# Norm weights of rotated tiles: from GpSimd to VectorE in the rotary projections

### What does this kernel compute?

```python
def rms_norm(x, g):
    xf = x.astype(jnp.float32)
    y = xf * lax.rsqrt(jnp.mean(xf * xf, axis=-1, keepdims=True) + EPS)
    return (y * g.astype(jnp.float32)).astype(x.dtype)

def axial_rope(x, row, col):
    ...
    x1, x2 = xf[..., : d // 2], xf[..., d // 2:]
    return jnp.concatenate([x1 * cos - x2 * sin, x2 * cos + x1 * sin], axis=-1).astype(x.dtype)

        # in each layer; group A has 16 heads of 32 in q and k, group B 8 heads of 64
        qa = axial_rope(rms_norm(qa.reshape(b, s, A_HEADS, 2, A_DK), diff_q_norm[l]), row, col)
        ka = axial_rope(rms_norm(ka.reshape(b, s, A_HEADS, 2, A_DK), diff_k_norm[l]), row, col)
        ka_c = rms_norm(ka_c.reshape(b, n_ctx, A_HEADS, 2, A_DK), diff_k_norm[l])
...
        qb = axial_rope(rms_norm(qb.reshape(b, s, B_HEADS, HEAD_DIM), gqa_q_norm[l]), row, col)
        kb = axial_rope(rms_norm(kb.reshape(b, s, B_KV_HEADS, HEAD_DIM), gqa_k_norm[l]), row, col)
```

### Which lines change?

For rotated tiles VectorE multiplies `nrm` by the gains in place, one product for q's heads and one for k's, after waiting for its own normalised tile; `normed` is signalled by the last of them. GpSimd's gain products for these tiles go, with the wait behind them; in their place it waits for its own preceding tile. Tiles that are not rotated keep their gain on GpSimd.

```diff
+    def gains_of(spec, t):
+        h0, h1 = span(spec, t)
+        return [q for q in spec["gain"] if h0 <= q[1] and q[2] <= h1]
...
-                dve.tensor_tensor(nrm[:, m % 2, 0:w].rearrange("p (h d) -> p h d", d=d),
-                                  ps[:, banks[n % len(banks)], 0:w].rearrange("p (h d) -> p h d", d=d),
-                                  spread(e, [P, nh, d], 2), ALU.mult).then_inc(*S["normed"].inc())
+                y = nrm[:, m % 2, 0:w].rearrange("p (h d) -> p h d", d=d)
+                ins = dve.tensor_tensor(y, ps[:, banks[n % len(banks)], 0:w].rearrange("p (h d) -> p h d", d=d),
+                                        spread(e, [P, nh, d], 2), ALU.mult)
+                if spec["rope"] is not None and t < XT:
+                    step(ins)
+                    for gain, a, b in gains_of(spec, t):
+                        ins = dve.tensor_tensor(y[:, a - h0:b - h0, :], y[:, a - h0:b - h0, :], spread(gain, [P, b - a, d], 1), ALU.mult)
+                ins.then_inc(*S["normed"].inc())
...
-                for gain, a, b in gains:
-                    ins = pool.tensor_tensor(x[:, a - h0:b - h0, :], x[:, a - h0:b - h0, :], spread(gain, [P, b - a, d], 1), ALU.mult)
-                step(ins)
                 cos, sin = (r[:, t, :] for r in spec["rope"])
+                if m:
+                    pool.wait_ge(*S["rotated"](m))
```

More of the change, by code:

```diff
@@ L856, in _ @@
                 x = nrm[:, m % 2, 0:w].rearrange("p (h d) -> p h d", d=d)
-                gains = [q for q in spec["gain"] if h0 <= q[1] and q[2] <= h1]
+                gains = gains_of(spec, t)
                 if spec["rope"] is None or t >= XT:
```

### What did one profiled run look like?

One profiled execution on the slowest core, in us unless ns is written; L12 is line 12 of the kernel. 1 busy time (PEld: TensorE's weight loads), 2 busy tenths in 40 slices (PEclk: granted clock), 3 DMA queues, 4 the chain that ended last, 5 costly groups with the idle time before them and its releaser, 6 DMA issues. The chain is left out here.

```text
span 4017.3 us, 50134 instructions
## 1 busy us (share of the span) xinstructions
PE 3770.7 (94%) x19076; PEld 2309.3 (57%) x19076; DVE 2022.4 (50%) x4153; ACT 1262.2 (31%) x2391; POOL 646.7 (16%) x823
## 2 busy tenths in 40 slices
PE   5999998999999999989999999999978999999998
PEld 3655556765744655467657446555555587448743
DVE  3377455632633377556425320764365444664465
ACT  3245324522622255345325121663322211001100
POOL 2400140011001300410100010003032001430033
PEclk8999999999999999989999999999999999999999
DMA  4101231001012101100010211000001222542244
GB/s 181 45 17 40 95 126 53 1 17 63 8 66 74 45 20 37 53 32 2 17 69 32 69 58 42 22 1 21 22 22 42 95 84 105 182 174 84 86 171 151
DMA packets 108940, 253.62 MB, mean 63 GB/s; under 512 B 5200, under 2 KB 33872, under 8 KB 108320
## 3 DMA queue, kind: packets, MB, share of 16 engines
q1 hardware_dynamic: 102624, 230.28, 16.3%
q10 hardware_dynamic: 4816, 14.16, 0.9%
q0 software_dynamic: 1264, 5.97, 0.4%
HBM read 223.14 MB, written 27.26 MB: 62 GB/s over the span
## 5 line engine op out<-in xcount | busy, mean ns | idle before, releaser
L679 PE MATMUL ps<-ring,hT 128*128 128x384 f32 (+3 forms) x2176 | 680.2, 470 | 14.2 <-PEq L270 6.1
L679 PEld LDWEIGHTS ps<-ring,hT 128*128 128x128 f32 x2176 | 390.7, 195 | 263.9 <-issue 139.9
L1094 DVE TENSOR_REDUCE stat_a<-ps 128x1 f32<-128x1280 f32 (+1 forms) x144 | 196.7, 1368 | 181.1 <-PE ps L953 181.0
L992 PE MATMUL ps<-hT,ring 128*128 128x512 f32 (+1 forms) x640 | 280.2, 551 | 0.0
L1609 PE MATMUL ps<-ring,YT 128*128 128x512 f32 x576 | 250.2, 592 | 1.3 <-PEq L1371 1.3
L1034 ACT ACTIVATE YT<-ps,stat_a 128x1280 f32<-128x1280 f32 (+1 forms) x144 | 177.5, 1233 | 199.7 <-DVE stat_a L1094 197.7
L2027 ACT ACTIVATE hid<-hid 128x1024 f32<-128x1024 f32 x32 | 33.8, 1057 | 548.7 <-DVE hid L2107 548.7
L2047 POOL TENSOR_TENSOR Wd<-ring 128x512 f32<-128x512 f32 x64 | 84.9, 1326 | 677.3 <-DMA ring<-in_w_down 604.5
L2005 PE MATMUL ps<-Wd,const 128*128 128x512 f32 x384 | 185.9, 593 | 0.1
L1609 PEld LDWEIGHTS ps<-ring,YT 128*128 128x128 f32 x576 | 108.1, 190 | 131.4 <-issue 131.4
L1984 PE MATMUL ps<-Hc,Wu 128*128 128x256 f32 x768 | 171.1, 379 | 1.9 <-DVE Wu L2076 1.9
(11 more groups left out here) (455 smaller groups left out, 6679.7 us busy)
## 6 DMA issues: line engine op xcount, KB each, us to landing
ring<-in_w_down SPq DMA_DIRECT2D x32, 2048.0 KB, 8.0
ring<-in_w_up SPq DMA_DIRECT2D x16, 2048.0 KB, 7.9
ring<-in_w_in SPq DMA_DIRECT2D x14, 2048.0 KB, 8.0
adaw_b<-in_w_ada SPq DMA_DIRECT2D x16, 1024.0 KB, 5.1
ring<-in_w_out SPq DMA_DIRECT2D x6, 2048.0 KB, 7.8
ring<-in_w_in SPq DMA_DIRECT2D x6, 1536.0 KB, 6.9
gates<-const SPq DMA_DIRECT2D x32, 256.0 KB, 2.3
x<-res SPq DMA_DIRECT2D x16, 512.0 KB, 2.9
```

Source lines behind the costliest of these rows:

```text
L679: mm = pe.matmul(ps[:, banks[n % len(banks)], 0:hi - lo], hT[:, k, t * P:(t + 1) * P], w[:, k, lo:hi], start=(k == 0), stop=(k == KC - 1))
L992: mm = pe.matmul(ps[:, GB, 0:hi - lo], pr.view(i0 + c)[:, k, b % 4 * P:(b % 4 + 1) * P], hT[:, k, lo:hi], start=(k == 0), stop=(k == KC - 1))
L1094: dve.tensor_reduce(st[:, i % 4, m:m + 1], scored_at(i, m), AX, ALU.max, negate=True)\
```

### What were the times without the change?

| what | value |
| --- | --- |
| time, median of 3 runs | 4024.2 us (4017.67 to 4027.12) |
| profiled execution: its time, its span | 4019.09 us, 4017.3 us |
| TensorE matmul, busy | 3770.7 us (94%) |
| VectorE, busy | 2022.4 us (50%) |
| ScalarE, busy | 1262.2 us (31%) |
| GpSimd, busy | 646.7 us (16%) |
| mean granted TensorE clock | 0.979 |

### What happened to the run time?

Change in run time: +0.20%.

| | before | after |
| --- | --- | --- |
| median of 20 runs | 4017.36 us | 4024.95 us |
| ratio to before | 1 | 1.0020 (95% interval 1.0014 to 1.0026) |
| profiled execution: time, span | 4019.09, 4017.3 us | 4031.8, 4030.0 us |
| TensorE, VectorE, GpSimd busy | 3770.7, 2022.4, 646.7 us | 3780.7, 2037.7, 600.7 us |

The kernel is 7.6 us slower by the medians. The ratio is an estimate from all runs, not the quotient of the two medians; its interval times 4017 us is 5.6 to 10.4 us. The profiled execution of after is a long one (4031.8 us against a median of 4024.95), so the 12.7 us between the two spans are not the effect; where they lie is told by stage.

A forecast was written before the change was run, and what follows sets the result against it. TensorE, 94% busy, was taken to set the end nearly everywhere. Second layer's stage A 2 to 3 us less, stage B between 1 us lost and 2 us won: 2 to 4 us off 4024.2, thus 4021 us, range 4013 to 4028.

The forecast's parts named there:

- nearly cancel: Second layer's stage B: VectorE's 0.7 us more against GpSimd's 2.23 us less, between 1 us lost and 2 us won.
- The first half: Second layer's stage B: VectorE's added gain products lengthen its chain through ScalarE by 0.7 us, over about four tiles.
- The other half of the cancelling: Second layer's stage B: GpSimd's 2.23 us less shortens the last latency to TensorE.
- the wait behind the rotation: Second layer's stage A: TensorE's 9.1 us wait for rotated tiles was to fall by 2 to 3 us.
- no effect: First layer's two rotated projections: TensorE shows no wait for rotated tiles there, so nothing was expected.
- The strongest way to the other side: Second layer's projections: VectorE's products stretch to about 1.5 us each tile, two banks pass on 12 us, 4036 us; slower 0.04.

### Why was the prediction wrong?

**The main cause.** The change made the kernel 7.6 us slower (ratio 1.0020), mostly in the second layer's stage B (the projection of attention group B), which grew from 101.2 to 107.8 us. That stage is paced by a loop of VectorE and ScalarE: normalised tile, five VectorE instructions that finish a piece of group A's norm, ScalarE's root, copy and square, and the next tile. Its period went from 10.23 to 11.84 us, and three steps of it make 4.85 of the stage's 6.6 us. Of the 1.61 us of a step, 0.79 us are the gain products, which now stand in the loop; 0.82 us come from the finishing of group A's norm, which now runs beside GpSimd's rotation where it ran beside GpSimd's gain products and only the start of the rotation. With the gain products left out on every engine the period was 11.05 us, and with GpSimd making useless products in their old place, and VectorE the real ones, 11.02 us: each term shown by itself, in the trace. With the change in group A alone the stage took 101.2 us and the period was 10.23 us. The rest of the balance lies in the first layer's stage B (2.6 us longer) and the second layer's stage A (2.7 us shorter).

**The step that failed.** The prediction held that in the second layer's stage B VectorE's 0.7 us more and GpSimd's 2.23 us less would nearly cancel, because less work on GpSimd would free VectorE from its company. The first half was right in size (0.79 us). The second had the wrong sign. Taking two instructions from GpSimd's order did not leave the stretch empty; the next ones moved up into it, and they are longer (a product of 512 elements and a sum of 384 where there had been products of 384 and 128). The Trainium skill, page "SBUF — State Buffer", section "Who interferes with whom", says that a VectorE instruction with two SBUF inputs contends with a GpSimd instruction that reads SBUF, and that the shared port pair is an exclusive lock. The trace agrees: with two SBUF inputs of 512 elements such an instruction took 0.68 us at the start of the piece and 1.64 us where it stood beside GpSimd's 512-element product, ending 0.55 us behind it.

**The other half of the cancelling.** The prediction also counted on a shorter way from the last tile's rotation to TensorE. It is shorter, and the wait for rotated tiles in that stage fell from 9.1 to 2.5 us; but TensorE then waited for the loop instead, 8.2 us for normalised tiles (2.6 us before) and 4.4 us for ScalarE's copy. A wait that ends last hides the one that ends just before it.

**What was right.** In the second layer's stage A, which has no such finishing between its tiles, the wait behind the rotation was to fall by 2 to 3 us of 9.1; it fell by 2.4 us, and the stage by 2.7 us. With the change in group A alone the kernel measured 0.9 us less than before, with an interval of 4.4 us less to 3.2 us more, so that the gain is seen in the trace and not resolved in the time.

**What was missed.** The first layer's stage B was put at no effect, since TensorE showed no wait for the rotation there. It lost 2.6 us in the trace: 1.3 us of idle time of TensorE and 1.4 us in which its matmuls ran longer (busy 128.8 us before, 130.2 us after), at a granted clock of 0.95 and 0.94. TensorE waits there for VectorE's part in the same norm of group A, and the waits grew:

```profile
PE ps L651 <- DVE sub_a_b L781: 2.0, 2, 1.7
```

```profile
PE ps L655 <- DVE sub_a_b L785: 3.6, 2, 2.5
```

They were 3.6 us in every kernel with group B's gain products on VectorE and 2.0 us in every kernel without them. Having no wait for the engine that is relieved says nothing of waits for the engine that is loaded.

**The strongest way to the other side.** It was told as VectorE's products stretching to twice their length and the two banks passing it on to TensorE. In stage B the products did not stretch (0.76 us for both), and the banks were not the way: with the bank handed back ahead of the gain products the kernel stayed at 1.0023 of before and the period at 11.82 us.

**Where luck came in.** The measured 4024.95 us lies inside the forecast range of 4013 to 4028 us, and the ratio of 1.0020 lies at the edge of the forecast 0.2%, but the way was the other one: 2 to 4 us less was forecast, 7.6 us more was measured. The time fell into the range because the forecast counted down from 4024.2 us, the median of three runs of the kernel before; over 20 runs that kernel took 4017.36 us, 6.8 us less.

### What carries over to other kernels?

Before work is moved from one engine to another, find the loop that paces the stage and ask whether the receiving engine is in it; its share of the span (50% here for VectorE) does not tell. Where VectorE and GpSimd take turns, as they did here, the cost is set by which GpSimd instructions stand beside VectorE's chain, not by how many there are: taking some away can bring longer ones into their place.

### What did the runs show of the hardware?

VectorE and GpSimd alternated so regularly that the price of company could be read off an instruction at a time: in the changed kernel VectorE's products of two SBUF operands of 512 elements ended 0.55 us behind the GpSimd instruction beside them (1708.68 against 1708.13, 1711.22 against 1710.67), its multiply-and-add by constants 0.28 us behind (1709.54 against 1709.26).

TensorE's own clock took a small part of the loss. The second layer's stage B before and after (us, busy of each engine with counts, granted clock, DMA share, GB/s), and of it the stretch from the last normalised tile to the end:

```profile
1649.50:1750.70 101.20, 88.57 (x362) 54.38 (x362) 45.96 (x94) 31.52 (x70) 56.52 (x62) 0.93 0.16 58
1732.04:1750.75 18.71, 17.77 (x156) 17.61 (x155) 0.29 (x1) 7.16 (x17) 0.46 (x1) 0.98 0.01 2
```

```profile
1652.50:1760.30 107.80, 91.70 (x362) 56.91 (x362) 53.18 (x110) 31.55 (x70) 45.19 (x46) 0.89 0.14 54
1740.28:1760.38 20.10, 19.16 (x156) 19.00 (x155) 0.29 (x1) 7.20 (x17) 0.45 (x1) 0.91 0.01 5
```

With as many matmuls, TensorE was idle for 16.1 us instead of 12.6 us (107.80 - 91.70 and 101.20 - 88.57), and busy for 3.1 us more. The granted clock, a mean of the two levels of 2.4 and 1.2 GHz, fell from 0.93 to 0.89 of the upper one over the stage. Not all of the 3.1 us is loss, though. Up to the last normalised tile VectorE's loop sets the pace, and a matmul that runs longer there only fills time in which TensorE would have waited: with the bank handed back ahead of the gain products the loop's three steps took 35.49 us at a granted clock of 0.90, in the changed kernel 35.53 us at 0.82. Behind the last normalised tile, where TensorE runs almost without a pause, the granted clock was 0.91 instead of 0.98 and the same matmuls took 1.4 us more. So of the stage's 6.6 us about 5.2 us come from the time to the last normalised tile and 1.4 us from TensorE at a lower clock behind it. It came after longer waits, but that the waits brought it about was not tried by itself.
